# The bias of the v rows as four 32-row products at the head of each token block, in a two-layer conv and gMLP trunk on eight cores

## The chip, the cores and the metric

The kernel runs as one program on the 8 NeuronCores of one Trainium2 chip. Each core takes one of the 8 prompt sequences (2048 tokens) and 16 of the 128 sample sequences, and loads all weights itself; the cores exchange nothing. The metric is the device time in microseconds of the slowest core. The engines of a core are TensorE (PE, matrix products into the eight banks of PSUM), VectorE (DVE), ScalarE (ACT), GpSimd (POOL, here mostly the queue that loads weights) and SyncE (SP, a queue of other transfers).

## The reference, cut to what matters

```python
def gmlp_module(h, w_in, b_in, ln_g, ln_b, w_s, b_s, w_out, b_out):
    a = jax.nn.gelu(h @ w_in + b_in)        # (B, T, 2E)
    u, v = a[..., :GMLP_WIDTH], a[..., GMLP_WIDTH:]
    v = layernorm(v, ln_g, ln_b)
    mixed = chunk_mix(v, w_s, b_s)          # per group of 256 columns, a 128x128 product over the chunk's tokens
    return (u * mixed) @ w_out + b_out, v
```

Layer 0 is a causal convolution module and a SwiGLU FFN, layer 1 this gMLP module and a second FFN. D is 1024, E (GMLP_WIDTH) 2048. The change concerns only `h @ w_in + b_in` for the v half of the columns: there `b_in` differs from column to column, and the v rows lie with the tokens on the partitions, so that the bias runs along the free dimension.

## The kernel before

The prompt's 2048 tokens are four tiles t = 0 to 3 of 512. A function `stages()` writes out one list of stages in order, and each engine walks that list and does its part of each stage, so that every engine has a fixed order and only semaphores join them. In layer 1 the order is v_tile(0), then for t = 0 to 3: u_tile(t), v_tile(t+1), o_tile(t).

- **v_tile(t)**, stages `v`: four token blocks q = 0 to 3 of 128 tokens. Block (t, q) fills a group of four PSUM banks, b0 to b0+3, one for each 512 of the 2048 v columns (nb = 0 to 3); blocks take banks 0 to 3 and 4 to 7 in turn. For a bank, TensorE adds up 8 products `Wv,Hg` (the contraction in 8 pieces) and one product `BVHL,ONESB`, which adds the bias: ONESB is 128x128 ones, and BVHL has the bias in its rows 0 and 1 (a rounded part and the remainder) and zeros in the other 126. Then ScalarE's GELU (L1285) takes two banks at a time to V (half 0 after nb = 1, half 1 after nb = 3), VectorE makes the row statistics (L1597 to L1359) and writes the normalised rows VNB (L1356). For t = 0 there are two buffers V, after that one, so that the GELU of a block waits for VNB of the block before.
- **fill(b, who)** is what TensorE calls before it begins a bank: it waits for the last reader of what the bank held.
- **ada(1, 5, 0) and ada(1, 5, 1)**: two small stages that compute the last gate of layer 1's modulation (`CS,Wada` on TensorE, 32 products of 17 columns, then `MOD` on VectorE). They stand behind block (1, 1) and block (1, 2), and use bank b0+3 of the group that the next block takes:

```python
    def v_tile(t):
        for q in range(4):
            emit(('v', t, q, bank4()))
            if t == 1 and q in (1, 2):
                ada(1, 5, q - 1, (bank_n[1] % 2) * 4 + 3)
```

- **u_tile(t)**: for each of 16 columns c of 128, the product with the u weights (`Hg,Wgu`, read by ScalarE's GELU L1301 to Uf) and the mix of the tokens (`WT,VNB`, read by VectorE's `MX<-PS`, L1359, then `UM`). **o_tile(t)**: the output product `UM,Wgo`; among its stages stand the next norm's squares (ScalarE L1140) and their sum (`Hg,ONESB` on TensorE).
- The rows of BVHL are prepared in layer 0's FFN (stages `gset`): VectorE clears BVHL, POOL loads the rounded part, SP the full part to ROW, and VectorE (L1359) forms the remainder.

Of the kernel before, what the change touches and what calls it, by code (L numbers as in the profile page):

```python
# [7 lines left out]
BF16 = mybir.dt.bfloat16  # L8
# [7 lines left out]
KC = 8  # L16
# [582 lines left out]
def lay_program(known):  # L599
# [67 lines left out]
    def at(name, kb, shape, dt=F32):  # L667

        lo = int(kb * 1024)
        size = int(np.prod(shape[1:])) * (4 if dt == F32 else 2)  # L670
        assert lo % 32 == 0 and lo + size <= TEMP, (name, kb)
        if (name, lo) not in made:
            v = nc.alloc_sbuf_tensor_at("%s_%d" % (name, len(made)), list(shape), dt, offset=WORK + lo)
            made[name, lo] = v[tuple(slice(None) for _ in shape)]
        return made[name, lo]
# [80 lines left out]
    SGT = [[at("SGT", kb, [128, NT]) for kb in kbs] for kbs in ((70.5, 72.5), (49.5, 51.5))]  # L756
    SGS = [at("SGS", kb, [128, KC, NS]) for kb in (61.5, 32.5)]
    R = at("R", 57.5, [128, EC, 128])
    ROW = R[0:2, :, :].rearrange("p c t -> p (c t)")
    WT = at("WT", 65.5, [128, 8, 128], BF16)  # L760
    BVHL = at("BVHL", 67.5, [128, E], BF16)
    TRILB = at("TRILB", 75.5, [128, 128], BF16)
    VS = [at("V", kb, [128, E]) for kb in (8, 49.5)]
    VNB = at("VNB", 16.25, [128, 4, E], BF16)
# [77 lines left out]
    def tensor(pe):  # L842
# [14 lines left out]
        for st in ORDER:  # L857
# [141 lines left out]
            elif k == 'v':  # L999
# [4 lines left out]
                if (t, q) == (0, 0):  # L1004
                    for nb in range(4):
                        fill(b0 + nb, [ACT.at('v', t, q, nb // 2)])
                    for kc in range(KC):
                        pe.wait_ge(*weights(('wv', kc // 2)))
                        for nb in range(4):
                            pe.engine.matmul(PS[:, b0 + nb, :], lhsT=H[:, kc, q * 128:(q + 1) * 128],  # L1010
                                             rhs=W['wv', kc // 2][:, kc % 2, nb * 512:(nb + 1) * 512],
                                             start=(kc == 0), stop=False)
                    for nb in range(4):
                        group(PS[:, b0 + nb, :], [(ONES, BVHL[:, nb * 512:(nb + 1) * 512])],
                              start=False).then_inc(*PE.did('v', t, q, nb))
                    continue
                for nb in range(4):
                    cols = slice(nb * 512, (nb + 1) * 512)
                    fill(b0 + nb, [ACT.at('v', t, q, nb // 2)])
                    group(PS[:, b0 + nb, :], [(H[:, kc, q * 128:(q + 1) * 128], W['wv', kc // 2][:, kc % 2, cols])  # L1020
                                              for kc in range(KC)] + [(ONES, BVHL[:, cols])]
                          ).then_inc(*PE.did('v', t, q, nb))
            elif k == 'sv':
                b = st[1]
                pe.wait_ge(*DVE.at('sn', 'g'))
# [321 lines left out]
    def vector(dve):  # L1347
# [24 lines left out]
        for st in ORDER:  # L1372
# [196 lines left out]
            elif k == 'gset':  # L1569
                if st[1] == 0:  # L1570
                    dve.wait_ge(*PE.at('dnx', 0, 0, 2, KC - 1))
                    v.memset(BVHL, 0.0).then_inc(*DVE.did('bv0'))
                elif st[1] == 1:
                    dve.wait_ge(*C['wst'].at())
                    dve.wait_ge(*C['tril'].at())
                    tt(WT, WT, TRILB.unsqueeze(1).broadcast_to([128, 8, 128]), ALU.mult).then_inc(*DVE.did('wt'))
                    o_n = PP_OFF['negm'][0]
                    dve.wait_ge(*C['bv'].at())
                    dve.wait_ge(*C['row'].at())
                    stt(BVHL[0:2, :], BVHL[0:2, :], PP[0:2, o_n:o_n + 1], ROW, ALU.mult, ALU.add).then_inc(*DVE.did('bv'))  # L1580
                else:
                    dve.wait_ge(*C['bs'].at())
                    for hb in range(2):
                        dve.wait_ge(*PE.at('r', hb))
                        for gg in range(4):
                            g = hb * 4 + gg
                            for c in (2 * g + 1, 2 * g):
                                ins = stt(R[:, c, :], PS[:, st[2 + hb], gg * 128:(gg + 1) * 128], ppc('glnb', c), R[:, 2 * g, :],
                                          ALU.mult, ALU.add)
                        ins.then_inc(*DVE.did('r', hb))  # L1590
# [92 lines left out]
    def gpsimd(pool):  # L1683
        g = pool.engine
        going = []

        def turn():

            if len(going) >= 3:
                pool.wait_ge(*going[-3])  # L1690

        def begun(c, *key):
            going.append(c.at(*key))

        for st in ORDER:
            k = st[0]
            if k == 'x':
                t = st[1]
                for c in ((0, 4) if t == 0 else (0,)):
                    i = c // 4 if t == 0 else t + 1  # L1700
                    n = 4 if t == 0 else KC
                    turn()
                    g.dma_start(out=x3(t, c, c + n), in_=xp_d[t, :, c:c + n, :]).then_inc(*C['x%d' % i].landed())
                    begun(C['x%d' % i])
            elif k == 'load':
                _, key, slot, old = st
                src, a, b = piece(key)
                if key[0] in ('wu', 'wo') and key[1] > 0:
                    src = SCR[key[0], key[2]]
                    pool.wait_ge(*C['keep%d' % ((0 if key[0] == 'wu' else 4) + key[2])].at())  # L1710
                if old is not None:
                    pool.wait_ge(*PE.at('free', old))
                    if old[0] in ('wu', 'wo') and old[1] == 0:
                        pool.wait_ge(*C['keep%d' % ((0 if old[0] == 'wu' else 4) + old[2])].at())
                if key == ('g', 0, 0):
                    pool.wait_ge(*C['bin0'].at())
                    pool.wait_ge(*C['bin1'].at())
                turn()
                g.dma_start(out=W[key].rearrange("p a b -> p (a b)"), in_=src).then_inc(*SLOTS[slot].landed(key))
                begun(SLOTS[slot], key)  # L1720
            elif k == 'taploads':
                for n, out, src in (('wk', WK, wk_d[:, :, :, :]), ('de', DE, de_d[:, :, :]), ('oq', OQ, oq_d[:, :])):
                    turn()
                    g.dma_start(out=out, in_=src).then_inc(*C[n].landed())
                    begun(C[n])
            elif k == 'staps':
                pool.wait_ge(*C['ctx'].at())
                pool.wait_ge(*C['pp'].at())
                g.tensor_tensor(out=CTXF, in0=CTXF, in1=WDW[:, :, 0:CTX].unsqueeze(2).broadcast_to([128, KC, NS, CTX]),
                                op=ALU.mult).then_inc(*POOL.did('staps'))  # L1730
            elif k == 'ln' and st[1]:
                h = st[1]
                mean = LN[h][0]
                pool.wait_ge(*DVE.at('lnv', h))
                for c in range(KC):
                    y = X[:, c, h * 1024:(h + 1) * 1024].rearrange("p (b s) -> p b s", b=4)
                    pool.wait_ge(*ACT.at('yq', h, 2 * c + 1))
                    g.tensor_tensor(out=y, in0=y, in1=mean.unsqueeze(1).broadcast_to([128, 4, 256]),
                                    op=ALU.subtract).then_inc(*POOL.did('lnm', h, c))
            elif k == 'gset' and st[1] == 0:  # L1740
                pool.wait_ge(*PE.at('dnx', 0, 0, 2, KC - 1))
                turn()
                g.dma_start(out=WT, in_=wsT_d[:, :, :]).then_inc(*C['wst'].landed())
                begun(C['wst'])
                pool.wait_ge(*ACT.at('nfin', ('f', 3), KC - 1))
                turn()
                g.dma_start(out=TRILB, in_=tril_d[:, :]).then_inc(*C['tril'].landed())
                begun(C['tril'])
                pool.wait_ge(*DVE.at('bv0'))
                turn()  # L1750
                g.dma_start(out=BVHL[0:2, :], in_=rw_d[0:2, 0:E]).then_inc(*C['bv'].landed())
                begun(C['bv'])

    def sync(sp):
        s = sp.engine
        for st in ORDER:
# [53 lines left out]
            elif k == 'gset' and st[1] < 2:  # L1810
                if st[1] == 0:
                    sp.wait_ge(*PE.at('dnx', 0, 0, 2, KC - 1))
                    sp.wait_ge(*DVE.at('xs', 0, 0))
                    s.dma_start(out=ROW, in_=rw_d[0:2, 0:E]).then_inc(*C['row'].landed())
                else:
                    sp.wait_ge(*DVE.at('bv'))
                    s.dma_start(out=R.rearrange("p (g two) t -> p g two t", two=2)[:, :, 0, :],
                                in_=rw_d[:, 3 * E:3 * E + D].rearrange("p (g t) -> p g t", g=8)).then_inc(*C['bs'].landed())
# [176 lines left out]
```

## Time and profile before

| | |
|---|---|
| median of 3 runs | 1804.94 us (1802.06 to 1806.97) |
| span of the profiled execution, slowest core (core 5) | 1796.8 us |
| spans of the other cores | 1783.9 to 1794.7 us |
| TensorE busy | 1641.6 us, 91% |
| VectorE, ScalarE, GpSimd busy | 927.9, 588.5, 91.2 us |
| mean granted TensorE clock, by die | 0.973, 0.970 |

Of the profiled execution the page gives the span from its first to its last instruction; no separate time of it is recorded, and the runs' median is 8.1 us longer than the span. Times in the rows below are microseconds from the start of the span on core 5, unless another core is named. The duration of a TensorE row reaches from its first product's start to its last product's modelled end, so that it runs over the start of the next row. One execution's stages were at 893.9 to 924.8 us (v_tile(0)), 973.0 to 1010.8 (v_tile(1)), 1083.1 to 1114.1 (v_tile(2)) and 1177.6 to 1208.7 (v_tile(3)).

### The profile page before, as it was taken

To read this page: it belongs to the slowest core of one execution; us is meant where nothing else is said; L and a number is where in the kernel's file an instruction comes from. 1 tells how busy PE (TensorE), PEld (TensorE's weight loads), DVE (VectorE), ACT (ScalarE), POOL (GpSimd) and SP (SyncE) were. 2 spreads that over 40 slices of the span, in tenths; PEclk is the share of its full clock that TensorE was granted. 3 is DMA by queue.
4 is the path that set the end of the run, shared out by engine and by line. 5 is a ranking of instruction groups with operands and counts; after the bars stand their busy time and mean duration, and the time that the engine had idled before them with its cause. 6 is when DMAs were issued, how large, how long until landed. Compare 5 with 4: busy or idle time off the path is not lost.

```text
span 1796.8 us, 27825 instructions; the slowest of 8 cores (1783.9 to 1796.8 us)
## 1 busy us (share of the span) xinstructions
PE 1641.6 (91%) x10184; PEld 889.0 (49%) x10184; DVE 927.9 (52%) x1773; ACT 588.5 (33%) x862; POOL 91.2 (5%) x126
## 2 busy tenths in 40 slices
PE   1878988679999999999999899999999999999996
PEld 1335545354464645656444444444464646555643
DVE  1363584474454546434565556565553444463456
ACT  2534554564411110113423333426561111111153
POOL 1110000040000000000000000000000000000000
PEclk9988999889999999999999999999999999999999
DMA  9991569115542316333236541417410301131013
GB/s 181 232 207 37 93 160 208 42 63 168 94 78 48 72 29 112 71 53 65 39 82 143 133 152 45 141 52 206 129 36 0 71 7 30 28 77 38 1 57 133
DMA packets 41897, 162.38 MB, mean 90 GB/s; under 512 B 3328, under 2 KB 15360, under 8 KB 27778
## 3 DMA queue, kind: packets, MB, share of 16 engines
q0 software_dynamic: 17568, 112.87, 30.9%
q1 hardware_dynamic: 24196, 47.73, 8.2%
q8 instruction: 84, 1.38, 0.3%
q14 instruction: 49, 0.40, 0.1%
HBM read 214.07 MB, written 27.72 MB: 135 GB/s over the span
## 4 chain that ended last, share of the span: by engine, by line
PE 71%; DMA 12%; DVE 6%; ACT 5%; issue 4%; DVEq 0%; SPq 0%; POOL 0%; ACTq 0%; POOLq 0%
PE PS L854 71%; DMA scr_z<-ZT 3%; DMA X<-xp 2%; DMA Wada<-w_ada 2%; DMA Wgu<-w_u 1%; DMA Wgo<-w_out 1%; DMA Wpw<-w_pw 1%; DVE X L1359 1%; DVE X L1351 1%; DVE ST L1597 1%; ACT Hf L1140 1%; DMA ZR<-scr_z 1%; ACT Uf L1301 1%; ACT L1113 0%; DVE VNB L1356 0%
## 5 line engine op out<-in xcount | busy, mean ns | idle before, releaser
L854 PE MATMUL PS<-HID,Wd 128*128 128x512 bf16 (+2 forms) x1792 | 323.7, 338 | 16.9 <-DVE HID L1351 16.3
L1359 DVE SCALAR_TENSOR_TENSOR X<-PS,MOD,X 128x512 f32<-128x512 f32 (+3 forms) x488 | 282.6, 630 | 100.7 <-PE PS L854 99.8
L1271 ACT ACTIVATE SGT<-PS 128x512 f32<-128x512 f32 (+1 forms) x220 | 112.6, 514 | 666.6 <-PE PS L854 632.7
L1351 DVE TENSOR_TENSOR HID<-SGT,PS 128x512 bf16<-128x512 f32 (+1 forms) x220 | 127.5, 583 | 373.8 <-PE PS L854 338.7
L854 PEld LDWEIGHTS PS<-HID,Wd 128*128 128x128 bf16 x1792 | 176.2, 99 | 155.4 <-issue 22.9
L854 PE MATMUL PS<-Hf,Wg 128*128 128x512 bf16 (+1 forms) x880 | 173.2, 340 | 6.1 <-DVE SGS L1351 4.0
L854 PE MATMUL PS<-Hf,Wu 128*128 128x512 bf16 (+1 forms) x880 | 172.2, 339 | 0.0
L854 PE MATMUL PS<-Hh,Wu 128*128 128x512 bf16 (+1 forms) x880 | 171.5, 338 | 0.0
L854 PE MATMUL PS<-Hh,Wg 128*128 128x512 bf16 (+1 forms) x880 | 171.5, 338 | 0.0
L854 PE MATMUL PS<-Hc,Wpw 128*128 128x512 bf16 x512 | 121.4, 397 | 17.6 <-DMA Wpw<-w_pw 9.2
L854 PE MATMUL PS<-Hg,Wgu 128*128 128x512 bf16 x512 | 120.9, 386 | 5.2 <-DMA Wgu<-w_u 3.3
L854 PEld LDWEIGHTS PS<-Hf,Wg 128*128 128x128 bf16 x880 | 85.9, 99 | 72.4 <-issue 6.9
L854 PE MATMUL PS<-UM,Wgo 128*128 128x512 bf16 x512 | 114.1, 383 | 7.6 <-DMA Wgo<-w_out 3.7
L854 PEld LDWEIGHTS PS<-Hf,Wu 128*128 128x128 bf16 x880 | 86.6, 98 | 67.9
L854 PEld LDWEIGHTS PS<-Hh,Wu 128*128 128x128 bf16 x880 | 86.1, 98 | 67.5
L854 PEld LDWEIGHTS PS<-Hh,Wg 128*128 128x128 bf16 x880 | 86.0, 98 | 67.2
L854 PE MATMUL PS<-Wv,Hg 128*128 128x512 bf16 x480 | 114.8, 382 | 3.6 <-DVE MOD L1351 3.1
L854 PE MATMUL PS<-ZR,U 128*128 128x256 bf16 x576 | 73.1, 283 | 24.4 <-DMA ZR<-scr_z 13.2
L854 PEld LDWEIGHTS PS<-Hc,Wpw 128*128 128x128 bf16 x512 | 50.9, 101 | 82.2 <-issue 29.3
L854 PEld LDWEIGHTS PS<-UM,Wgo 128*128 128x128 bf16 x512 | 50.1, 99 | 69.2 <-issue 11.5
L854 PEld LDWEIGHTS PS<-ZR,U 128*128 128x128 bf16 x576 | 56.7, 100 | 43.4 <-issue 30.5
L854 PEld LDWEIGHTS PS<-Hg,Wgu 128*128 128x128 bf16 x512 | 48.7, 99 | 58.7 <-issue 10.3
(201 smaller groups left out, 1522.5 us busy)
## 6 DMA issues: line engine op xcount, KB each, us to landing
Wada<-w_ada POOLq DMA_DIRECT2D x24, 1024.0 KB, 11.9
Wgu<-scr_wu POOLq DMA_DIRECT2D x12, 1024.0 KB, 6.1
Wgo<-scr_wo POOLq DMA_DIRECT2D x12, 1024.0 KB, 5.3
Wg<-w_gate POOLq DMA_DIRECT2D x10, 1024.0 KB, 14.3
Wu<-w_up POOLq DMA_DIRECT2D x10, 1024.0 KB, 13.8
Wd<-w_down POOLq DMA_DIRECT2D x10, 1024.0 KB, 12.3
X<-xp SPq DMA_DIRECT2D x8, 1024.0 KB, 18.1
Wpw<-w_pw POOLq DMA_DIRECT2D x6, 1024.0 KB, 18.1
```

The source lines that it names most:

```text
L854: ins = pe.engine.matmul(out, lhsT=a, rhs=m, start=(start and i == 0), stop=(stop and i == n - 1))
L1140: a.activation(out=H[:, c:c + 4, :], in_=x3(nid[1], c, c + 4), func=AF.Square).then_inc(*ACT.did('nsq', nid, c))
L1271: a.activation(out=SGT[place][hc % 2][:, 0:n], in_=PS[:, b1, 0:n], func=AF.Silu).then_inc(*ACT.did('sg', l, u, sub, hc))
L1301: a.activation(out=UF[i], in_=PS[:, b1, :], func=AF.Gelu_apprx_tanh, bias=ppc('binu', c)).then_inc(*ACT.did('um', t, c))
L1351: return v.tensor_tensor(out=out, in0=in0, in1=in1, op=op)
L1359: return v.scalar_tensor_tensor(out=out, in0=in0, scalar=s, in1=in1, op0=op0, op1=op1)
L1597: ins = v.bn_stats(out=s[:, 6 * i:6 * i + 6], in_=V[:, i * 512:(i + 1) * 512])
```

## The change

The four bias products of a block move to its head, ahead of its 32 products with weights. Each now takes 32 rows in place of 128: bank nb uses rows 32nb to 32nb+31 of ONESB and BVHL. BVHL shrinks from 2048 columns to 512 and holds the 512 bias columns of bank nb in rows 32nb and 32nb+1. All four `fill` calls of a block now stand ahead of its first product. In the diff only the parts of TensorE and the preparation are kept.

```diff
-    ROW = R[0:2, :, :].rearrange("p c t -> p (c t)")
+    ROW = R.rearrange("p c t -> p (c t)")
-    BVHL = at("BVHL", 67.5, [128, E], BF16)
+    BVHL = at("BVHL", 67.5, [128, 512], BF16)
...
                 if (t, q) == (0, 0):
                     for nb in range(4):
                         fill(b0 + nb, [ACT.at('v', t, q, nb // 2)])
+                    for nb in range(4):
+                        rows = slice(32 * nb, 32 * nb + 32)
+                        group(PS[:, b0 + nb, :], [(ONES[rows, :], BVHL[rows, :])], stop=False)
                     for kc in range(KC):
...
-                    for nb in range(4):
-                        group(PS[:, b0 + nb, :], [(ONES, BVHL[:, nb * 512:(nb + 1) * 512])],
-                              start=False).then_inc(*PE.did('v', t, q, nb))
                     continue
                 for nb in range(4):
+                    fill(b0 + nb, [ACT.at('v', t, q, nb // 2)])
+                for nb in range(4):
+                    rows = slice(32 * nb, 32 * nb + 32)
+                    group(PS[:, b0 + nb, :], [(ONES[rows, :], BVHL[rows, :])], stop=False)
+                for nb in range(4):
                     cols = slice(nb * 512, (nb + 1) * 512)
-                    fill(b0 + nb, [ACT.at('v', t, q, nb // 2)])
                     group(PS[:, b0 + nb, :], [(H[:, kc, q * 128:(q + 1) * 128], W['wv', kc // 2][:, kc % 2, cols])
-                                              for kc in range(KC)] + [(ONES, BVHL[:, cols])]
-                          ).then_inc(*PE.did('v', t, q, nb))
+                                              for kc in range(KC)], start=False).then_inc(*PE.did('v', t, q, nb))
...
-                    dve.wait_ge(*C['bv'].at())
-                    dve.wait_ge(*C['row'].at())
-                    stt(BVHL[0:2, :], BVHL[0:2, :], PP[0:2, o_n:o_n + 1], ROW, ALU.mult, ALU.add).then_inc(*DVE.did('bv'))
+                    dve.wait_ge(*C['bv'].all())
+                    dve.wait_ge(*C['row'].all())
+                    for nb in range(4):
+                        rows, cols = slice(32 * nb, 32 * nb + 2), slice(nb * 512, (nb + 1) * 512)
+                        ins = stt(BVHL[rows, :], BVHL[rows, :], PP[rows, o_n:o_n + 1], ROW[rows, cols], ALU.mult, ALU.add)
+                    ins.then_inc(*DVE.did('bv'))
...
-                g.dma_start(out=BVHL[0:2, :], in_=rw_d[0:2, 0:E]).then_inc(*C['bv'].landed())
-                begun(C['bv'])
+                for nb in range(4):
+                    rows = slice(32 * nb, 32 * nb + 2)
+                    g.dma_start(out=BVHL[rows, :], in_=rw_d[rows, nb * 512:(nb + 1) * 512]).then_inc(*C['bv'].landed(nb))
+                begun(C['bv'], 3)
```

The load of ROW by SP becomes four transfers in the same way, and the column `negm` of the constants repeats its pattern every 32 rows.

The order on TensorE shows two places. The first is v_tile(1) from the first ada stage (`Wada_97`) to the wait for its bank, which is bank 3 of block (1, 2). Before (rows of the banks nb = 1 and 2, which repeat those of nb = 0, are left out):

```order
L854 MATMUL PS<-BVHL_193,ONESB 128x512
L854 MATMUL PS<-CS,Wada_97 128x17 [waits act_done,slot2]
L854 MATMUL PS<-CS,Wada_97 128x17 x31
L854 MATMUL PS<-Wv_89,Hg_5740 128x512 x2
L854 MATMUL PS<-Wv_90,Hg_5740 128x512 x2
L854 MATMUL PS<-Wv_91,Hg_5740 128x512 x2
L854 MATMUL PS<-Wv_92,Hg_5740 128x512 x2
L854 MATMUL PS<-BVHL_193,ONESB 128x512
...
L854 MATMUL PS<-Wv_89,Hg_5740 128x512 [waits dve_done]
L854 MATMUL PS<-Wv_89,Hg_5740 128x512
```

Of the change:

```order
L854 MATMUL PS<-CS,Wada_97 128x17 [waits act_done,slot2]
L854 MATMUL PS<-CS,Wada_97 128x17 x31
L854 MATMUL PS<-BVHL_193,ONESB 128x512 [waits dve_done]
L854 MATMUL PS<-BVHL_193,ONESB 128x512 x3
L854 MATMUL PS<-Wv_89,Hg_5740 128x512 x2
L854 MATMUL PS<-Wv_90,Hg_5740 128x512 x2
L854 MATMUL PS<-Wv_91,Hg_5740 128x512 x2
L854 MATMUL PS<-Wv_92,Hg_5740 128x512 x2
```

The wait for VectorE (its `MOD`, the reader of the ada stage's bank) moved from ahead of the fourth bank, 27 products behind the ada stage, to directly behind it. The same holds at the second ada stage (`Wada_98`) and block (1, 3).

The second place is the start of v_tile(2), behind the last mix product of u_tile(1) (`WT,VNB`, the 16th column). Before:

```order
L854 MATMUL PS<-WT_192,VNB_197 128x128 x3
L854 MATMUL PS<-Wv_89,Hg_5602 128x512 [waits act_done]
L854 MATMUL PS<-Wv_89,Hg_5602 128x512
L854 MATMUL PS<-Wv_90,Hg_5602 128x512 x2
L854 MATMUL PS<-Wv_91,Hg_5602 128x512 x2
L854 MATMUL PS<-Wv_92,Hg_5602 128x512 x2
L854 MATMUL PS<-BVHL_193,ONESB 128x512
L854 MATMUL PS<-Wv_89,Hg_5602 128x512 [waits dve_done]
```

Of the change:

```order
L854 MATMUL PS<-WT_192,VNB_197 128x128 x3
L854 MATMUL PS<-BVHL_193,ONESB 128x512 [waits act_done,dve_done]
L854 MATMUL PS<-BVHL_193,ONESB 128x512 x3
L854 MATMUL PS<-Wv_89,Hg_5602 128x512 x2
L854 MATMUL PS<-Wv_90,Hg_5602 128x512 x2
```

The first product of the tile waited for ScalarE alone and now waits for VectorE too. The banks of block (2, 0) were last read by Uf of column 15 (bank 0), MX of column 14 (bank 1), MX of column 15 (bank 2) and Uf of column 12 (bank 3). In v_tile(3) the last of them is again MX of column 15 (bank 3); in v_tile(1) it is Uf of column 15.

## Rows read from the trace of the kernel before

**Rows 1.** The page: the chain that ended last, by engine.

```profile
PE 71%; DMA 12%; DVE 6%; ACT 5%; issue 4%; DVEq 0%; SPq 0%; POOL 0%; ACTq 0%; POOLq 0%
```

**Rows 2.** The tile BVHL: count, min/median/max ns, first and last start.

```profile
L854 PEld LDWEIGHTS PS<-BVHL,ONESB x64: 97/98/152, 900.6 to 1208.3; 128*128 128x128 bf16 x64
L854 PE MATMUL PS<-BVHL,ONESB x64: 379/379/634, 900.8 to 1208.5; 128*128 128x512 bf16 x64
L1359 DVE SCALAR_TENSOR_TENSOR BVHL<-BVHL,PP,R x1: 2334/2334/2334, 586.5 to 586.5; 2x2048 bf16<-2x2048 bf16 x1
```

**Rows 3.** Order of time on PE, start of v_tile(2): start, duration, [idle before].

```profile
1083.06 1.89 PE L854 MATMUL PS<-Wv,Hg 128*128 128x512 bf16 x8 [0.54 <-ACT Uf L1301]
1084.78 0.38 PE L854 MATMUL PS<-BVHL,ONESB 128*128 128x512 bf16 x1
1085.00 1.89 PE L854 MATMUL PS<-Wv,Hg 128*128 128x512 bf16 x8
```

**Rows 4.** Order of time on PE, v_tile(1) and the start of o_tile(0).

```profile
973.04 1.89 PE L854 MATMUL PS<-Wv,Hg 128*128 128x512 bf16 x8
...
988.58 0.96 PE L854 MATMUL PS<-CS,Wada 128*128 128x17 bf16 x32
...
997.48 3.31 PE L854 MATMUL PS<-Wv,Hg 128*128 128x512 bf16 x8 [2.10 <-DVE MOD L1351]
...
1008.85 1.89 PE L854 MATMUL PS<-Wv,Hg 128*128 128x512 bf16 x8 [0.98 <-DVE MOD L1351]
...
1012.22 2.10 PE L854 MATMUL PS<-UM,Wgo 128*128 128x512 bf16 x9 [1.27 <-ACT V L1285]
```

**Rows 5.** The chain that ended last, v_tile(1): start, duration, what.

```profile
981.07 1.03 ACT V L1285
...
997.20 0.15 DVE MOD L1351
...
1001.32 1.03 ACT V L1285
...
1008.57 0.15 DVE MOD L1351
...
1011.05 1.03 ACT V L1285
```

**Rows 6.** Order of time on PE, stretches behind idle time.

```profile
45.43 8.75 PE L854 MATMUL PS<-Hc,Wpw 128*128 128x512 bf16 x32 [5.34 <-DMA Wpw<-w_pw]
...
172.95 6.38 PE L854 MATMUL PS<-Hc,Wpw 128*128 128x512 bf16 x16 [3.56 <-ACT RSc L1113]
...
1041.56 8.75 PE L854 MATMUL PS<-UM,Wgo 128*128 128x512 bf16 x32 [2.93 <-DMA Wgo<-w_out]
```

**Rows 7.** The same wait as at 997.48 on core 0, order of time on PE.

```profile
990.69 1.89 PE L854 MATMUL PS<-Wv,Hg 128*128 128x512 bf16 x8 [2.09 <-DVE MOD L1351]
```

**Rows 8.** Order of time on DVE: MX of column 15, u_tile(1) and u_tile(2).

```profile
1083.94 0.74 DVE L1359 SCALAR_TENSOR_TENSOR MX<-PS,PP,R 128x512 f32<-128x512 f32 x1
...
1179.22 0.74 DVE L1359 SCALAR_TENSOR_TENSOR MX<-PS,PP,R 128x512 f32<-128x512 f32 x1
```

**Rows 9.** Order of time on PE, behind v_tile(2), start of v_tile(3), start of o_tile(2).

```profile
1122.37 1.89 PE L854 MATMUL PS<-Hg,ONESB 128*128 128x512 bf16 x8 [1.17 <-ACT Hg L1140]
...
1177.63 1.89 PE L854 MATMUL PS<-Wv,Hg 128*128 128x512 bf16 x8
...
1211.23 7.07 PE L854 MATMUL PS<-UM,Wgo 128*128 128x512 bf16 x32 [2.35 <-ACT V L1285]
```

**Rows 10.** The chain that ended last, v_tile(0) to u_tile(0), and the loads behind it.

```profile
900.99 34.31 PE PS L854 x272
935.39 0.43 DVE VFs L1351
...
941.55 9.38 DMA Wgu<-w_u
```

**Rows 11.** Order of time on DVE: the last VNB of v_tile(0).

```profile
931.68 1.54 DVE L1356 TENSOR_SCALAR VNB<-V,ST 128x1024 bf16<-128x1024 f32 x2
```

More of the change, by code:

```diff
@@ L1009, in tensor @@
                         for nb in range(4):
-                            pe.engine.matmul(PS[:, b0 + nb, :], lhsT=H[:, kc, q * 128:(q + 1) * 128],
+                            ins = pe.engine.matmul(PS[:, b0 + nb, :], lhsT=H[:, kc, q * 128:(q + 1) * 128],
                                              rhs=W['wv', kc // 2][:, kc % 2, nb * 512:(nb + 1) * 512],
-                                             start=(kc == 0), stop=False)
-                    for nb in range(4):
-                        group(PS[:, b0 + nb, :], [(ONES, BVHL[:, nb * 512:(nb + 1) * 512])],
-                              start=False).then_inc(*PE.did('v', t, q, nb))
+                                             start=False, stop=(kc == KC - 1))
+                            if kc == KC - 1:
+                                ins.then_inc(*PE.did('v', t, q, nb))
                     continue
                 for nb in range(4):
+                    fill(b0 + nb, [ACT.at('v', t, q, nb // 2)])
[3 more added lines that the diff above has]
+                for nb in range(4):
                     cols = slice(nb * 512, (nb + 1) * 512)
-                    fill(b0 + nb, [ACT.at('v', t, q, nb // 2)])
                     group(PS[:, b0 + nb, :], [(H[:, kc, q * 128:(q + 1) * 128], W['wv', kc // 2][:, kc % 2, cols])
-                                              for kc in range(KC)] + [(ONES, BVHL[:, cols])]
-                          ).then_inc(*PE.did('v', t, q, nb))
+                                              for kc in range(KC)], start=False).then_inc(*PE.did('v', t, q, nb))
             elif k == 'sv':
@@ L1813, in sync @@
                     sp.wait_ge(*DVE.at('xs', 0, 0))
-                    s.dma_start(out=ROW, in_=rw_d[0:2, 0:E]).then_inc(*C['row'].landed())
+                    for nb in range(4):
+                        rows = slice(32 * nb, 32 * nb + 2)
+                        s.dma_start(out=ROW[rows, 0:E], in_=rw_d[rows, 0:E]).then_inc(*C['row'].landed(nb))
                 else:
@@ L1927 @@
         'bdwr': rq(conv_b_dw[0]), 'lngr': rq(conv_ln_g[0]), 'lnbr': rq(conv_ln_b[0]),
-        'negm': np.array([0.0, -1.0] + [0.0] * 126, np.float32).reshape(128, 1),
+        'negm': np.tile(np.array([0.0, -1.0] + [0.0] * 30, np.float32), 4).reshape(128, 1),
     }
```

## The prediction, made before the changed kernel ran

> **What bounds the kernel now.** I read the chain of work that ended last first. TensorE holds 71% of it [rows 1], so a TensorE product saved is time saved only where TensorE itself is that chain; the four v tiles have to be looked at one by one. Then I read the order of time on TensorE through them, and beside it the chain.
>
> A bank costs 8 weight products and one bias product. From the start of one bank to that of the next it is 1085.00 - 1083.06 = 1.94 us [rows 3], 0.216 us a product. The 0.38 us of one row is the time until its result is out, not its price [rows 2, 3]. A block of four banks is 36 products, 7.77 us, of which the bias is 4 x 0.216 = 0.864 us. Over 16 blocks that is 13.8 us, the most that the change could touch.
>
> The tiles differ. In v_tile(0) TensorE runs on without a stop into u_tile(0): one piece of 34.31 us in the chain, up to the sample's v at 935.39 [rows 10]. In v_tile(1) the chain leaves TensorE. It goes GELU, statistics, VNB, MOD, then back to TensorE for one bank, twice [rows 5]: TensorE stood 2.10 and 0.98 us until MOD [rows 4]. Behind v_tile(2) TensorE waits for ScalarE's squares (1.17 us), and behind v_tile(3) for the last GELU (2.35 us) [rows 9]: there the row chain of ScalarE and VectorE, with its single buffer V, is the limit.
>
> **The price of the new bias products.** No row of before shows a product on 32 rows. Call the new price of the bias of a block x; the old one is 0.864. The lower bound: four products side by side last as long as one, 0.216, plus three steps of loading weights. Such a step is bounded by the 17-column products: 32 in 0.96 us, less the last one's own 0.17 that the row includes by its modelled end (an estimate: 0.38 less 495 columns at 0.42 ns), so 0.79/31 = 0.025 us [rows 2 to 4]. That gives x = 0.29. The upper bound is that nothing overlaps: 0.864, and with the result time exposed at both ends, 2 x (0.379 - 0.216) = 0.33 [rows 2], 1.19. I take the middle: side by side, but with the array emptied once ahead and once behind, x = 0.29 + 0.33 = 0.62. So a block saves 0.24 us, 3.9 us over all sixteen if nothing else happened.
>
> The row shows a full-height product's step of 0.216 and a result after 0.379 [rows 2, 3]. The Trainium skill (TensorE: Matmul & The Clock Gate, section on packing small matmuls) states 3.07 times for four 32-row products of 512 columns; by that figure x would be an estimate of 0.864/3.07 = 0.28, and the sum below 12.3 in place of 15.4. The Trainium skill (TensorEngine Tiling, Key Properties) also states that changing the tiling mode drains the engine, which speaks for a price at both ends; with it the sum stays at 15.4.
>
> **What moves: the waits.** All four waits of a block now stand ahead of its first product, and behind them TensorE's whole queue. This is where I see the time go. Tile by tile:
>
> *v_tile(0).* Its banks were free long before; 4 x 0.24 = 1.0 us saved, -1.0. It holds, as the mix does not wait: the last VNB ends at 933.22 [rows 11] and TensorE gets to 935.39 - 1.0 at the earliest. The loads behind it are asked for when TensorE frees a slot and the chain runs through them [rows 10], so the gain passes on.
>
> *v_tile(1).* Block (1, 0) waits for Uf of column 15, on which TensorE does not stand now [rows 4]; no change. The GELU of its second half comes 0.24 earlier, so the first MOD ends at 997.35 - 0.24 = 997.11 [rows 5]. TensorE has ended the ada stage at about 989.3 [rows 4] and now stands from there: about 8 us, where it used to do three banks. It starts at 997.11 + 0.13 = 997.24 (MOD's end to the product now, 997.35 to 997.48) [rows 4, 5]. From there to the second GELU: x, then 32 products, 31 x 0.216 + 0.379 + 0.08 = 7.16, plus what the clock costs. Behind idle time of 2.9 to 3.6 us TensorE ran slower for a stretch: 32 products in 8.75 in place of 7.07 (1.68 lost), 16 in 6.38 in place of 15 x 0.216 + 0.379 = 3.62 (2.76 lost) [rows 6, 9]. I take 1.7 and keep 2.8 as the bound. Sum 0.62 + 7.16 + 1.7 = 9.48, so the GELU starts at 1006.72, where it started at 1001.32 [rows 5]: +5.4. VectorE's part follows unchanged (1001.32 to 1008.72, 7.40): the second MOD ends at 1014.12. TensorE has finished block (1, 2) and the second ada stage at about 1007.3 and stands about 7 us again, starts block (1, 3) at 1014.25, and the last GELU starts at 1014.25 + 9.48 = 1023.73, where it was 1011.05 [rows 5]. So +12.7. o_tile(0) waits for exactly this GELU, at 1012.22 [rows 4], and gets all of it.
>
> *v_tile(2).* The head now waits for MX of column 15, which ends at 1083.94 + 0.74 = 1084.68 [rows 8]. With 0.14 for the hand-over, 1084.82 against 1083.06 [rows 3]: +1.76. TensorE's own saving does not count, as ScalarE's squares end the stage [rows 9]; only the first block's 0.24 shortens the row chain. +1.5.
>
> *v_tile(3).* Likewise: MX ends at 1179.96 [rows 8], start 1180.10 against 1177.63 [rows 9], +2.47, less 0.24: +2.2. The last GELU is what o_tile(2) waits for [rows 9].
>
> *Preparation.* VectorE's 2.33 us instruction [rows 2] becomes four of a quarter of the columns, 4 x 0.58, with perhaps 0.1 us more each. POOL and SP issue three more transfers each, of 2 rows. All of it lies in layer 0's FFN, some 300 us ahead of the first use, under TensorE's products, so zero; without that cover the added part is about 1 us.
>
> Sum: -1.0 + 12.7 + 1.5 + 2.2 = **+15.4 us** on the profiled span of 1796.8. The median stands 8.1 us above that span, and I add the difference to it: 1804.9 + 15.4 = **1820.3 us**. Written for any x the sum is 15.4 + 9(x - 0.62), since x counts four times in v_tile(0), three times in v_tile(1) and once in each of the others.
>
> **The rivals.**
>
> 1. *No overlap.* The 32-row products go one behind the other, or pay more at the switches: x = 0.86 to 1.19, sum +17.6 to +20.5, 1822.5 to 1825.4. For it: no row shows two products at once. Against it: the four use different rows and different banks, so neither holds the other up.
> 2. *The clock costs more.* 2.8 in place of 1.7 at both long stands adds 2.2. At the new heads of v_tile(2) and (3) TensorE stands some 2.3 us; behind 2.10 us on core 5 eight products took 3.31 in place of 1.89 [rows 4], on core 0 behind 2.09 they took 1.89 [rows 7], and 2.35 us cost nothing [rows 9]. If both cost 1.4: +2.8. 1822.5 to 1825.3.
> 3. *Part is given back in o_tile(0).* TensorE waits there 2.93 us for Wgo and then runs slowly (8.75) [rows 6]. If that load did not depend on TensorE, a late start would hide it: up to 2.9 + 1.7 = 4.6 back, 1815.7. Against it: its slot is freed by products of o_tile(0) itself.
> 4. *Faster: the waits stay covered.* The place is the stand ahead of blocks (1, 2) and (1, 3). If MOD came no later than the ada stage's end plus a microsecond, the stands would cost what they cost now and x alone would count: at 0.29, 0.57 x 16 = 9.2 us less, or 1795.7. It decides where the two stands and the two heads together add less than the products save, some 9 us; I find 8 + 7 us for the stands. Against it is VectorE's fixed order: MOD stands behind the whole of block (1, 1), whose statistics and VNB run until 997.20 [rows 5].
> 5. *Nothing measurable.* Savings at x = 0.29 against stands half as long as I read them: 1800 to 1810.
>
> **How the numbers follow.** A measurement of this kernel can tell about 0.3%, 5.4 us, from no change. Forecast (x 0.29 to 0.8, clock 1.7 each) 0.60; rival 1, 0.12; rival 2, 0.14; rival 3, 0.07; rival 4, 0.03; rival 5, 0.04. Slower by over 0.3% holds in the forecast and rivals 1 to 3, 0.93; rival 5 is the 0.04 within it and rival 4 the 0.03 of faster. The range takes x from 0.29 (12.4, with a measurement's 2 to 3 us below it, or rival 3) to rivals 1 and 2 (20.4, with as much above): 1813 to 1827.
>
> **What would show it.** Right: on TensorE two waits for MOD of about 8 and 7 us ahead of blocks (1, 2) and (1, 3), with no other product between them and the ada stages; the head of v_tile(2) and (3) waiting for MX until about 1.8 and 2.5 us after today's start; four bias products whose starts lie closer than 0.216, and 0.5 to 0.7 us from the first of them to the first weight product; from 973 to the first product of o_tile(0) 51.9 us in place of 39.2; all later stages of unchanged length. Wrong: bias products 0.216 apart (rival 1), shorter waits in o_tile(0) (rival 3), no wait for MOD at the heads (rival 4). The prediction fails as a whole if TensorE can start banks 0 to 2 of a block while bank 3 is still held; the text of the change puts all four waits first, so I don't expect it.

## The result, and where the time went

The changed kernel takes 1817.16 us (median of 4 runs, 1815.21 to 1822.14), the kernel before 1803.5 us beside it (4 runs, 1796.73 to 1806.97). The ratio is 1.0087, 95% interval [1.0056, 1.0119]: slower by 13.7 us as the difference of the medians and by 15.7 us as the ratio has it, where 1820.3 us and +15.4 were forecast. In these terms the interval runs from +10 to +21 us. Run again on another chip it gave 1.0095 [1.0057, 1.0133]. On some chips part of the runs were disturbed by a lower clock of a whole die; they are left out of every ratio and of every time given below.

The table is worked out from the order of time on TensorE, core by core: from the first product of a stage to the first product of the next, median over the 8 cores. The idle time ahead of v_tile(2) and v_tile(3) thus falls in u_tile(1) and u_tile(2).

| stage | before | after | difference | forecast |
|---|---|---|---|---|
| v_tile(0) | 31.1 | 29.3 | -1.8 | -1.0 |
| u_tile(0) | 47.7 | 47.05 | -0.65 | 0 |
| v_tile(1) | 37.5 | 51.1 | +13.6 | +12.7 |
| o_tile(0) | 39.5 | 36.95 | -2.55 | 0 |
| u_tile(1), head of v_tile(2) | 31.9 | 33.7 | +1.8 | +1.76 |
| v_tile(2) and o_tile(1) | 62.0 | 62.5 | +0.5 | -0.24 |
| u_tile(2), head of v_tile(3) | 31.2 | 33.7 | +2.5 | +2.47 |
| v_tile(3) and o_tile(2) | 64.45 | 66.1 | +1.7 | -0.24 |
| u_tile(3) and o_tile(3) | 63.2 | 63.5 | +0.3 | 0 |

The sum is +15.4. Medians of pieces do not add up to the median of the whole: taken in one piece on each core, from the start of v_tile(0) to the end of o_tile(3), the stretch is 408.6 us before and 422.2 after, +13.6. The rest of the program behind it is as long as before (492.06 and 491.75 us). u_tile(0) scatters by more than its difference (44.4 to 48.5 us over the cores before, 44.5 to 47.8 after), so that row says nothing.

The page of the profile after, section 4, the chain by engine (before: [rows 1]); TensorE's share of the chain hardly moves:

```profile
PE 72%; DMA 10%; DVE 7%; ACT 5%; issue 4%; DVEq 0%; SPq 0%; POOL 0%; ACTq 0%; POOLq 0%
```

What TensorE waited for, in the changed kernel, core 6, the slowest: total us, times, longest us.

```profile
PE PS L854 <- DVE MOD L1356: 15.0, 2, 8.2
...
PE PS L854 <- ACT V L1290: 5.5, 3, 4.0
PE PS L854 <- DVE MX L1364: 4.6, 2, 2.3
```

Here is the loss: 15.0 us for MOD in two waits, where before there were 2.10 and 0.98 [rows 4], and 4.6 us for MX, for which TensorE did not wait at all.

The tile BVHL after the change (count, min/median/max ns, first and last start), answering to [rows 2]:

```profile
L854 PEld LDWEIGHTS PS<-BVHL,ONESB x64: 90/91/101, 897.2 to 1215.9; 32*128 32x128 bf16 x64
L854 PE MATMUL PS<-BVHL,ONESB x64: 371/385/604, 897.2 to 1215.9; 32*128 32x512 bf16 x64
...
L1364 DVE SCALAR_TENSOR_TENSOR BVHL<-BVHL,PP,R x4: 734/742/752, 589.6 to 591.8; 2x512 bf16<-2x512 bf16 x4
```

A product on 32 rows has its result after 385 ns, as long as one on 128 rows (379). What was gained cannot be read here; it has to be read from the starts.

Order of time on TensorE, core 6, changed kernel, v_tile(0): start, duration, [idle before].

```profile
904.56 0.39 PE L854 MATMUL PS<-BVHL,ONESB 32*128 32x512 bf16 x4
905.12 6.85 PE L854 MATMUL PS<-Wv,Hg 128*128 128x512 bf16 x31 [0.16 <-issue]
911.90 0.40 PE L854 MATMUL PS<-BVHL,ONESB 32*128 32x512 bf16 x4
```

A block now lasts 911.90 - 904.56 = 7.34 us, against 7.77. Less 32 weight products of 0.216 (6.91) the bias of a block costs 0.43 us, against 0.864. This is x; the prediction took 0.62. (31 records stand where 32 products ran: one is missing from the trace.)

The same view, v_tile(1) and the first product of o_tile(0), answering to [rows 4]:

```profile
974.32 0.39 PE L854 MATMUL PS<-BVHL,ONESB 32*128 32x512 bf16 x4
...
981.66 0.40 PE L854 MATMUL PS<-BVHL,ONESB 32*128 32x512 bf16 x4
981.99 7.08 PE L854 MATMUL PS<-Wv,Hg 128*128 128x512 bf16 x31
988.90 0.96 PE L854 MATMUL PS<-CS,Wada 128*128 128x17 bf16 x32
998.08 0.62 PE L854 MATMUL PS<-BVHL,ONESB 32*128 32x512 bf16 x4 [8.21 <-DVE MOD L1356]
999.02 8.01 PE L854 MATMUL PS<-Wv,Hg 128*128 128x512 bf16 x31 [0.33 <-issue]
1006.87 0.96 PE L854 MATMUL PS<-CS,Wada 128*128 128x17 bf16 x32
1014.65 0.61 PE L854 MATMUL PS<-BVHL,ONESB 32*128 32x512 bf16 x4 [6.83 <-DVE MOD L1356]
1015.60 8.25 PE L854 MATMUL PS<-Wv,Hg 128*128 128x512 bf16 x31 [0.33 <-issue]
1025.12 7.07 PE L854 MATMUL PS<-UM,Wgo 128*128 128x512 bf16 x31 [1.27 <-ACT V L1290]
```

After each ada stage TensorE stands until MOD, with no weight product between, for 8.21 and 6.83 us. Behind each stand a block is slow: from 998.08 to 1006.87 are 8.79 us, where the block at 974.32 took 7.34.

The same view at the heads of v_tile(2) on core 6 and on core 7, and in v_tile(3) on core 6, answering to [rows 3] and [rows 9]:

```profile
1095.66 0.40 PE L854 MATMUL PS<-BVHL,ONESB 32*128 32x512 bf16 x4 [2.31 <-DVE MX L1364]
1095.99 1.04 PE L854 MATMUL PS<-Wv,Hg 128*128 128x512 bf16 x4
1097.23 7.53 PE L854 MATMUL PS<-Wv,Hg 128*128 128x512 bf16 x27 [0.20 <-issue]
```

```profile
1089.47 0.40 PE L854 MATMUL PS<-BVHL,ONESB 32*128 32x512 bf16 x4 [2.31 <-DVE MX L1364]
1089.80 7.08 PE L854 MATMUL PS<-Wv,Hg 128*128 128x512 bf16 x32
```

```profile
1192.27 0.44 PE L854 MATMUL PS<-BVHL,ONESB 32*128 32x512 bf16 x4 [2.31 <-DVE MX L1364]
1192.65 8.67 PE L854 MATMUL PS<-Wv,Hg 128*128 128x512 bf16 x32
...
1227.32 8.39 PE L854 MATMUL PS<-UM,Wgo 128*128 128x512 bf16 x32 [3.98 <-ACT V L1290]
```

Both heads wait 2.31 us for MX. Then the cores part: on core 7 the block behind takes its usual time, on core 6 the same products end 1.7 us later. The granted clock (PEclk in the rows, the share of TensorE's full clock of 2.4 GHz) shows the difference. Busy times of TensorE in four stretches of core 6 (us, busy (count), PEclk, DMA share, GB/s):

```profile
981.99:988.90 6.91, 6.86 (x35) 1.00 0.12 25
998.08:1006.87 8.79, 8.46 (x36) 0.81 0.29 119
...
1095.66:1104.69 9.03, 8.82 (x35) 0.81 0.27 109
1192.27:1201.25 8.98, 8.98 (x36) 0.81 0.26 106
```

Ahead of the stands the granted clock is 1.00, 2.4 GHz. A mean of 0.81 over a block behind a stand is a part of it at 1.2 GHz: in the head block of v_tile(2) the clock is 0.50 from 1097 to 1100 us and 1.00 from 1101 us on. Behind the first stand of v_tile(1) the price is 8.79 - 7.34 = 1.45 us on core 6, the least of the eight; the block takes 8.79 to 9.32 us over the cores, at the median 1.7 us more than 7.34. In v_tile(2) and (3) it is 1.7 us too, on 5 of 8 cores in this execution.

### The profile page after: what moved, and what is told of

It reads as the page before. It is cut to its first block, busy times and chain, and to the rows that moved or that the text cites. A ratio compares the mean times of both kernels' runs of the same rounds, so it can differ in the third digit from the quotient of the medians.

```text
span 1813.7 us, 27695 instructions; the slowest of 8 cores (1800.5 to 1813.7 us)
## 1 busy us (share of the span) xinstructions
PE 1631.1 (90%) x10045; PEld 886.0 (49%) x10184; DVE 928.8 (51%) x1776; ACT 587.3 (32%) x862; POOL 92.3 (5%) x129
## 4 chain that ended last, share of the span: by engine, by line
PE 72%; DMA 10%; DVE 7%; ACT 5%; issue 4%; DVEq 0%; SPq 0%; POOL 0%; ACTq 0%; POOLq 0%
PE PS L854 72%; DMA scr_z<-ZT 3%; DMA X<-xp 2%; DMA Wada<-w_ada 2%; DMA Wpw<-w_pw 1%; DVE X L1364 1%; DMA scr_b<-BBR 1%; ACT Hf L1145 1%; DVE X L1356 1%; DVE SG L1361 1%; DVE ST L1605 1%; ACT Hg L1145 1%; DVE TMf L1364 0%; ACT V L1290 0%; DVE VNB L1361 0%
## 5 line engine op out<-in xcount | busy, mean ns | idle before, releaser
L854 PE MATMUL PS<-Wv,Hg 128*128 128x512 bf16 x467 | 110.1, 394 | 1.8 <-issue 1.5
L854 PEld LDWEIGHTS PS<-Wv,Hg 128*128 128x128 bf16 x480 | 47.2, 101 | 61.7 <-issue 12.2
```

The lines of the kernel that those rows point to most:

```text
L854: ins = pe.engine.matmul(out, lhsT=a, rhs=m, start=(start and i == 0), stop=(stop and i == n - 1))
```

## The experiments

Each ratio is to the kernel before, timed beside the experiment on the same chip. Stage times are medians over the cores, in us, as in the table above.

**Waits and price apart.** The first three take the change to pieces. e1 puts the old full-height products together at the head of the block, and so moves the waits and nothing else (the preparation is the old one):

```diff
-                        group(PS[:, b0 + nb, :], [(ONES[rows, :], BVHL[rows, :])], stop=False)
+                        group(PS[:, b0 + nb, :], [(ONES, BVHL[:, nb * 512:(nb + 1) * 512])], stop=False)
```

> The waits moved, the products not made smaller: BVHL as before the change, four bias products on all 128 rows, but together at the head of each block behind all four waits. Theory (the moved waits cost the time, the 32-row products save some): v_tile(0) stays at 31.1 us as before, v_tile(1) 51.2 + 3 x 0.43 = 52.4 us (37.5 before, 51.2 with the change), the whole +17 to +20 us. Rival (the change of the array's tiling, or its clock, costs the time and the order does not matter): v_tile(1) within 3 us of 37.5 and the whole within 5 us of before.

Measured: 1812.4 us, ratio 1.0100 [1.0084, 1.0117]. v_tile(1) 52.3, u_tile(1) and u_tile(2) 33.7 each, v_tile(0) 31.1 as before. Moving the waits costs by itself as much as the whole change (the two intervals overlap); the loss is theirs. One thing differs from the change: the same wait of 2.31 us stands at both heads, but the block behind it was slow on 2 of the 16 occasions only (core 6 here):

```profile
1091.02 1.02 PE L854 MATMUL PS<-BVHL,ONESB 128*128 128x512 bf16 x4 [2.31 <-DVE MX L1362]
1091.88 7.07 PE L854 MATMUL PS<-Wv,Hg 128*128 128x512 bf16 x31
```

e2 is the other half: the 32-row products stay, each at the head of its own bank behind that bank's own wait (only block (0, 0) keeps its four together):

```diff
                 for nb in range(4):
+                    cols = slice(nb * 512, (nb + 1) * 512)
                     fill(b0 + nb, [ACT.at('v', t, q, nb // 2)])
-                for nb in range(4):
                     rows = slice(32 * nb, 32 * nb + 32)
                     group(PS[:, b0 + nb, :], [(ONES[rows, :], BVHL[rows, :])], stop=False)
-                for nb in range(4):
-                    cols = slice(nb * 512, (nb + 1) * 512)
```

> The products made smaller, the waits not moved: one bias product on 32 rows at the head of each bank, with that bank's own wait, in all blocks but (0, 0), which keeps the four together. Theory: v_tile(1) back to 37 to 41 us, the waits for MOD 2 us or less each; a lone 32-row product costs about as much as a group of four, some 0.4 us against 0.216, so v_tile(0) 31.1 + 12 x 0.2 - 0.4 = 33 us; the whole +3 to +8 us. Rival 1 (changing the tiling costs nothing when a product stands alone): v_tile(0) 30.7 us and the whole within 3 us of before. Rival 2 (the 32-row products as such cost the time of the change): the whole +14 us or more.

Measured: 1801.6 us, ratio 1.0045 [1.0028, 1.0063]; u_tile(1) and u_tile(2) 31.9 and 31.3, as before, v_tile(1) 38.4. The moved waits are gone, and about 8 us of loss remain. It is price: v_tile(0) is 1.9 us longer than before, v_tile(2) with o_tile(1) 3.0 and v_tile(3) with o_tile(2) 2.5. Core 6, v_tile(0):

```profile
900.72 0.39 PE L854 MATMUL PS<-BVHL,ONESB 32*128 32x512 bf16 x1
901.03 1.90 PE L854 MATMUL PS<-Wv,Hg 128*128 128x512 bf16 x8
902.87 0.38 PE L854 MATMUL PS<-BVHL,ONESB 32*128 32x512 bf16 x1
```

A bank lasts 2.15 us, so a single 32-row product among full-height ones costs 2.15 - 8 x 0.216 = 0.42 us, twice a full-height one.

e3 keeps the change's order and the 32 rows, but all four products use the same rows 0 to 31:

```diff
-                    group(PS[:, b0 + nb, :], [(ONES[rows, :], BVHL[rows, :])], stop=False)
+                    group(PS[:, b0 + nb, :], [(ONES[0:32, :], BVHL[0:32, nb * 512:(nb + 1) * 512])], stop=False)
```

> As the change, but the four 32-row products of a block all use rows 0 to 31 (BVHL with 2048 columns as before the change), so that they cannot lie side by side. Theory (different rows make them run at once): the bias of a block costs 0.43 + 3 x 0.2 = 1.0 to 1.1 us in place of 0.43, v_tile(0) 31.1 + 4 x 0.2 = 31.9 us (29.3 with the change), v_tile(1) 53 us, the whole +18 to +22 us. Rival (a 32-row product is cheap by itself, whatever its rows): v_tile(0) 29.3, v_tile(1) 51.2, the whole as with the change, +14.

Measured: 1816.7 us, ratio 1.0128 [1.0108, 1.0148], some 23 us. Core 6, v_tile(0):

```profile
895.45 1.03 PE L854 MATMUL PS<-BVHL,ONESB 32*128 32x512 bf16 x4
896.42 7.08 PE L854 MATMUL PS<-Wv,Hg 128*128 128x512 bf16 x31
903.43 1.03 PE L854 MATMUL PS<-BVHL,ONESB 32*128 32x512 bf16 x4
```

A block lasts 7.98 us, so x = 1.07. The three kernels fit two numbers. Going to 32 rows and back costs 0.207 us once; each product that uses the same rows as the one ahead costs 0.216, and each on other rows next to nothing. Then four on the same rows cost 0.864 + 0.207 = 1.07 (e3), one alone 0.216 + 0.207 = 0.42 (e2), four side by side 0.42 as well (0.43 in the change).

v_tile(0) takes 31.8 us, as expected. v_tile(1) takes 54.5, 1.5 more than expected: the blocks behind the first stand (7.7 us) take 10.7 us at the median, 2.8 more than the undisturbed 7.98, where the change pays 1.7; the granted clock over such a block is 0.72 on core 7. Why the clock costs more here is not shown.

**Curing the long stands.** e4 is the change with VectorE's and TensorE's lists rearranged: VectorE does MOD ahead of the statistics of blocks (1, 1) and (1, 2), not behind them.

```diff
         for q in range(4):
+            early = t == 1 and q in (1, 2)
+            if early:
+                emit(('adat', 1, 5, q - 1))
             emit(('v', t, q, bank4()))
-            if t == 1 and q in (1, 2):
-                ada(1, 5, q - 1, (bank_n[1] % 2) * 4 + 3)
+            if early:
+                emit(('ada', 1, 5, q - 1, (bank_n[1] % 2) * 4 + 3))
+                free(('ada', 1, 5, q - 1))
```

> The change, with VectorE's two MOD instructions ahead of the statistics of block (1, 1) and (1, 2) in place of behind them; TensorE's order is untouched. Theory (the stands ahead of blocks (1, 2) and (1, 3) are VectorE's order and nothing else): both waits for MOD gone, v_tile(1) 34 to 36 us in place of 51.2, the whole 15 us less than with the change, 0 to -4 against before. Rival 1 (VectorE then stands before MOD and delays the rows, so that the wait turns into one for V): v_tile(1) 40 us or more. Rival 2 (the bank is held by something else too): a wait of some us stays at the head of block (1, 2).

Measured: 1796.0 us, ratio 1.0012 [0.9999, 1.0024], 16.5 us less than e1 on the same chip. v_tile(1) 34.2. Core 6:

```profile
978.60 0.96 PE L858 MATMUL PS<-CS,Wada 128*128 128x17 bf16 x32
980.04 0.40 PE L858 MATMUL PS<-BVHL,ONESB 32*128 32x512 bf16 x4 [0.48 <-DVE MOD L1360]
980.60 6.85 PE L858 MATMUL PS<-Wv,Hg 128*128 128x512 bf16 x31 [0.16 <-issue]
```

The wait of 8.21 us is 0.48 now. So it was VectorE's order, and not MOD's own time, that made the stands. v_tile(1) is 3.3 us shorter than before the change and v_tile(0) 1.8, and the total does not show it: 0 to 4 us below before were expected. The heads and what follows them are as long as in the change (33.7 us each, 62.4 and 66.3), together 6.6 us above before. At the median of the cores o_tile(0) takes 38.2 us, not more than before (39.5), but it scatters, and on core 5, where TensorE gets there early, it waits 5.03 us for Wgo (2.93 before [rows 6]) and runs slowly behind it:

```profile
1034.45 9.78 PE L858 MATMUL PS<-UM,Wgo 128*128 128x512 bf16 x32 [5.03 <-DMA Wgo<-w_out]
```

e5 cures the same two blocks in the other way: the change, but blocks (1, 2) and (1, 3) go bank by bank as in e2. e6 is e5 with a cover at the heads: in the first block of v_tile(2) and v_tile(3) the 8 weight products of the first bank go ahead of the four bias products and their waits. e7 is e4 with that cover.

```diff
+                if t > 1 and q == 0:
+                    fill(b0, [ACT.at('v', t, q, 0)])
+                    group(PS[:, b0, :], [(H[:, kc, q * 128:(q + 1) * 128], W['wv', kc // 2][:, kc % 2, 0:512])
+                                         for kc in range(KC)], stop=False)
+                    for nb in range(1, 4):
+                        fill(b0 + nb, [ACT.at('v', t, q, nb // 2)])
...
```

> The change, but blocks (1, 2) and (1, 3) alone take their waits and their 32-row bias product bank by bank, as in the second experiment. Theory: the two stands of 8 and 7 us are gone and nothing else changes: v_tile(1) 38 us in place of 51.2, the heads of v_tile(2) and (3) still stand 2.3 us each for MX, v_tile(0) 29.3; the whole 13 us less than with the change, 0 to +4 us against before. Rival (the heads, not these two blocks, carry the loss): the whole within 5 us of the change.

> As the kernel with the two blocks bank by bank, and in the first block of v_tile(2) and (3) the 8 weight products of the first bank stand ahead of the four bias products and of the waits for the other three banks. Theory: the wait for MX is covered, u_tile(1) and u_tile(2) back to 31.9 and 31.2 us (33.7 with the change), v_tile(3) within 0.5 us of 33.6; v_tile(0) 29.3. The whole -1 to -4 us against before, 4 less than without this edit. Rival (the stands at the heads cost nothing, as the row chain of ScalarE and VectorE sets the end): the same time as without the edit.

> As the kernel with MOD ahead of the statistics, with the same edit at the heads of v_tile(2) and (3). Theory: v_tile(1) 34.2 us, the heads as before the change, the whole 4 us less than with MOD early alone, -2 to -5 us against before; part of the 3 us that v_tile(1) is shorter than before comes back in o_tile(0) as longer waits for Wgo. Rival: the heads do not count, no difference to MOD early alone (+2).

e8 asks what the earlier MOD is worth without the change: the kernel before with the edit of e4 alone.

> The kernel before, with nothing but the two MOD instructions ahead of the statistics of blocks (1, 1) and (1, 2). It tells what of the gain belongs to the order of MOD and not to the 32-row products. Theory: v_tile(1) 34.5 to 35.5 us in place of 37.5, v_tile(0) 31.1, and most of the gain lost again in waits of o_tile(0) for Wgo; the whole 0 to -2 us. Rival: the whole as low as the kernel with 32-row products and MOD early with covered heads, so that the 32-row products give nothing.

Measured on one chip (e7's and e8's kernels ran once more later, as e11 and e12):

| run | ratio to before | 95% | v_tile(1) | u_tile(1) | u_tile(2) | v_tile(3), o_tile(2) |
|---|---|---|---|---|---|---|
| e5 | 1.0016 | 1.0004 to 1.0029 | 37.05 | 33.7 | 33.7 | 66.3 |
| e6 | 1.0004 | 0.9989 to 1.0019 | 37.1 | 31.9 | 31.2 | 65.5 |
| e7 | 0.9972 | 0.9958 to 0.9985 | 34.2 | 31.9 | 31.2 | 65.5 |
| e8 | 0.9983 | 0.9969 to 0.9996 | 35.1 | 31.95 | 31.2 | 64.1 |

In e5 v_tile(1) is 14.1 us shorter than in the change and as long as before: the two stands are the whole of its loss. The cover takes 1.8 and 2.5 us off the heads (e5 to e6), as much as the change had added there; the total falls by 2.4 us (1796.5 to 1794.1), where 4 were expected. With both cures the kernel is faster than before, 1789.8 us. But e8 stands beside it with 1790.8 us, some 3 us below before where 0 to 2 were expected: most of this gain is VectorE's order and not the bias. One row shows where the cheaper bias ends, core 6 of e7, the start of o_tile(2):

```profile
1192.60 8.75 PE L858 MATMUL PS<-UM,Wgo 128*128 128x512 bf16 x32 [3.97 <-ACT V L1310]
```

The four products of v_tile(3) save TensorE time, and TensorE spends it waiting for the last GELU: 3.97 us, 2.35 before [rows 9], and the products behind it take 8.75 us in place of 7.07.

**What is the bias itself worth?** e9 is e7 with v_tile(3) in the old form, full-height products bank by bank (BVHL is 128 x 2048 again, each bank's bias on its own rows and columns), since nothing can be gained there. The change was run again beside it.

> The kernel of e7, but v_tile(3) takes its bias as full-height products bank by bank, as before the change (BVHL is 128 x 2048 again, the bias of bank nb in rows 32nb and 32nb+1), while v_tile(0) to v_tile(2) keep the groups of four 32-row products, with VectorE's MOD early and the first block of (2,0) covered by the first bank's products; the first block of v_tile(3) begins in the old order too. Theory (in v_tile(3) the row chain of VectorE is the bound, so a cheaper bias gains nothing there and the waits at a block's head only push o_tile(2) back): stage v_tile(3) 33.6 us (34.2 in e7), the wait for V ahead of o_tile(2) back from 3.98 to about 2.35 us, stage o_tile(2) 30.5 to 30.9 us (31.4), the rest as in e7; in all about 1.5 us less than e7, 5 to 8 us under the kernel before. Rival (the groups of four do gain something in v_tile(3)): that stage is no shorter than in e7, and the whole is as e7 or slower, 0 to 5 us under the kernel before.

> The change as it was, on the chip of e9, to set its loss beside e9's time: both theories expect its measured loss again, 1.003 to 1.012 of the kernel before, with v_tile(1) near 51 us and waits for MOD near 8 and 7 us.

Measured: e9 0.9989 [0.9955, 1.0023], e10 1.0095 [1.0057, 1.0133]. The interval of e9 holds what both theories expect, so the stages have to speak. v_tile(3) with o_tile(2) takes 65.3 us, 0.25 less than in e7 and not 1.5 less. Core 6:

```profile
1196.01 8.75 PE L858 MATMUL PS<-UM,Wgo 128*128 128x512 bf16 x32 [2.68 <-ACT V L1318]
```

The wait for the GELU is shorter, 2.68 us, but the block behind it is as slow. Expected was 2.35. The direction held and the size did not; where the other 0.3 us of v_tile(3) comes from (33.9 against 33.6) stays open.

> The kernel of e7 again (groups of four in every block, MOD early, the heads of v_tile(2) and v_tile(3) covered), beside the kernel of e8. Theory (the groups of four gain what their price and the chain leave: 1.7 us in v_tile(0), 0.9 in v_tile(1), 1.1 in v_tile(2) with o_tile(1), a loss of 1.5 in v_tile(3) with o_tile(2)): 1 to 3 us less than the kernel of e8 in the same call, 4 to 6 us less than before. Rival (the loads of o_tile(0) and the clock's steps take it all): no difference from the kernel of e8 beyond the interval.

> The kernel before with VectorE's MOD early alone, as e8, beside e11. Both theories expect 0.997 to 0.9995 of the kernel before; v_tile(1) 35.1 us.

Measured: e11 1790.2 us, 0.9983 [0.9962, 1.0004]; e12 1789.6 us, 0.9981 [0.9968, 0.9994]. It came out as the rival has it: once the waits are cured, the cheaper bias makes no difference that can be measured. e7 was 1.0 us below e8 and e11 is 0.5 above e12, so a gain of a microsecond is not excluded. It saves 1.8 us in v_tile(0), 0.9 in v_tile(1) (34.2 against 35.1) and 0.9 in v_tile(2) with o_tile(1) (60.9 against 61.8), and gives back 1.1 in v_tile(3) with o_tile(2) (65.5 against 64.4). In this profile o_tile(0) was 2.7 us longer (39.1 against 36.4), but it scatters from 36.7 to 41.1 within e9 alone. The version to keep is the kernel before with the earlier MOD, the simpler of two that are equally fast as far as these runs can tell.

## Why the prediction was right, and where it was off

**The forecast was the right case, slower by the moved waits**, and the time lies in its range. Its steps one by one:

*The price x.* Forecast 0.62, measured 0.43. This is the term that was mis-sized. The sum was 0.29 for four products side by side, plus 0.33 for results exposed at both ends. The overlap is better than 0.29 supposed (three further products add about 5 ns each, not 25), and the switch costs 0.207, not 0.33. It shows in v_tile(0): -1.8 in place of -1.0. With x = 0.43 the prediction's own formula gives 15.4 + 9 x (0.43 - 0.62) = +13.7; that the difference of the medians is 13.7 too is chance, as the interval shows. One sign missed with x: from the first bias product to the first weight product 0.5 to 0.7 us were forecast, and it was 0.33 (981.66 to 981.99). The prediction cited 3.07 times from the Trainium skill (TensorE: Matmul & The Clock Gate, packing small matmuls), by which x is an estimate of 0.28; among full-height products it is 0.864/0.43 = 2.0 times here. The Trainium skill (TensorEngine Tiling, Key Properties) says that a change of the tiling mode drains the engine; e2 and e3 agree that there is a price, and put it at 0.2 us.

*v_tile(1).* Forecast stands of about 8 and 7 us, measured 8.21 and 6.83 on core 6. Forecast 51.9 us on core 5, measured 51.6. The clock behind the first stand was taken at 1.7; it cost 1.45 to 2.0 us, 1.7 at the median of the cores.

*Heads of v_tile(2) and v_tile(3).* Forecast +1.76 and +2.47, measured +1.8 and +2.5.

*Rival 2, the clock at the heads*, was given 0.14 together with a larger price at the long stands. The larger price at the long stands did not come in the change (it did in e3); the price at the heads did, on 5 of 8 cores, 1.7 us each (forecast 1.4). It is why v_tile(2) with o_tile(1) and v_tile(3) with o_tile(2) are up by 0.5 and 1.7 us, where -0.24 each was forecast and later stages were to keep their length.

*Rival 3, part given back in o_tile(0)*, was given 0.07. The stage was 2.55 us shorter at the median, of up to 4.6. On core 5, with the waits for Wgo that [rows 6] show before:

```profile
1038.02 7.07 PE L854 MATMUL PS<-UM,Wgo 128*128 128x512 bf16 x32 [0.87 <-DMA Wgo<-w_out]
...
1048.59 7.07 PE L854 MATMUL PS<-UM,Wgo 128*128 128x512 bf16 x32 [2.72 <-DMA Wgo<-w_out]
```

The wait is hardly shorter there (2.72 for 2.93), as argued; what is gone on this core is the slow block behind it, 7.07 for 8.75. Core 5 is not typical, though: the waits for Wgo in o_tile(0), added up on each core, are 3.7 us at the median before and 1.85 after, and on six of the eight cores they got shorter by 1.7 us or more. So the prediction's reason against this rival does not hold on most cores of this execution. How much of the 2.55 is the change's own is not shown: e8 and e12, one kernel in two executions, have o_tile(0) at 38.0 and 36.4 us.

So the total is better than its parts, and that is luck. In the profiles the too high x (0.8 in v_tile(0)), o_tile(0) (2.55) and u_tile(0) (0.65) pull one way; the clock at the heads (some 2.7) and v_tile(1) (0.9 more than forecast, as it took 39.2 us before on the forecast's core 5 but 37.5 at the median) pull the other. What was right by its mechanism is the largest term, the two stands, and the two heads.

*Preparation at nothing.* VectorE's four instructions take 742 ns each, 2.97 us together, where 4 x 0.58 and a bit more was forecast, against 2.33 [rows 2]. v_tile(0) began at 892.35 us in this execution and at 889.0 before; but over the experiments the kernels with the old preparation began at 887.1 to 888.2 (e1, e3, e8) and those with the new one at 888.15 to 889.3 (e2, e4 to e7); the later e12, with the old one, began at 890.6, and e10, the change again, at 889.4: no loss that can be told from scatter.

*Rivals 1, 4 and 5* fell. The group is side by side (its four results are out 0.40 us after the first start, 1.03 in e3), the waits were not covered, and the stands were not half as long.

## What to carry to other kernels

Putting small instructions together puts their waits together: ask of each wait which bank or buffer it guards, when its last reader on the other engine ends in that engine's own order, and what stands behind it in the queue. Here the waits cost 18 us (e1), and the cheaper products can give back 7 at most (16 x (0.864 - 0.43)). A gain on an engine counts only in stages where it is the chain, and the neighbour's order (here VectorE's MOD behind a block of statistics) can be worth more than the products.

## What the runs showed of the hardware

Small products side by side were worth having only in a group: a lone 32-row product cost 0.42 us where a full-height one costs 0.216 (e2).

The same wait of 2.31 us at the heads was followed by a slow block on 5 of 8 cores in v_tile(2) and in v_tile(3) of the change, and on 6 and 7 of 8 when it ran again, but on 2 of 16 occasions behind the full-height group of e1, and behind the same-rows group of e3 on 6 of 8 in v_tile(2) and 2 of 8 in v_tile(3). The runs don't tell why, and a wait of 2.3 us has to be priced at nothing or at 1.7 us.
